# Halving the last six weight grains and pacing them piece by piece

### What is the reference?

```python
x = x + 0.5 * swiglu(rmsnorm(x, ffn1_norm), w_gate1, w_up1, w_down1)     # D_FF = 2816
p = rmsnorm(x, mix_norm) @ w_in                                          # 1536 columns: u, v, z
y_a = gelu(u) * (causal W_s @ headnorm(gelu(v)) + b)                     # 8 heads, chunks of 128
y_b = pool_mixer(z, pool_w, pool_scale)                                  # windows 2, 4, 8, 16
x = x + concat(y_a, y_b) @ w_out
x = x + 0.5 * (silu(h @ w_gate2) * (h @ w_up2)) @ w_down2                # h = rmsnorm(x, ffn2_norm)
out = rmsnorm(x, final_norm)
```

### Which lines change?

Grains 70 to 74 (the last six without the very last) are laid out and loaded as two contiguous halves of 1024 elements per partition; the last keeps its four pieces. TensorE waits for each half by itself. The 14 pieces are paced among themselves: from the fifth on, a piece is issued when the piece four before it has landed in full. The first four wait for whole grains 67, 68, 68 and 69. The wait for a free slot stays.

```diff
-PIECED = {LAST - 1: (1024, 1024), LAST: (768, 768, 256, 256)}
+HALVES_FROM = LAST - 5
+PIECED = {n: (GRAIN // 2, GRAIN // 2) for n in range(HALVES_FROM, LAST)}
+PIECED[LAST] = (768, 768, 256, 256)
+PIECES = [(n, i) for n in range(HALVES_FROM, LAST + 1) for i in range(len(PIECED[n]))]
+PIECES_AHEAD = 4
...
-                if n >= PACED:
+                if PACED <= n < HALVES_FROM:
                     sp.wait_ge(*loaded(n - AHEAD))
...
                 for i, width in enumerate(PIECED[n]):
+                    at = PIECES.index((n, i))
+                    if at < PIECES_AHEAD:
+                        sp.wait_ge(*loaded(HALVES_FROM - AHEAD + (at + 1) // 2))
+                    else:
+                        sp.wait_ge(piece_loaded[PIECES[at - PIECES_AHEAD]], 16)
                     sp.dma_start(w_raw[:, n % RING, lo:lo + width], piece_of(n, lo, width)).then_inc(
                         piece_loaded[n, i], 16)
```

### Where does the old version spend its time?

The page is one execution under the profiler, slowest core; times in us unless marked ns, Lnnn a source line. Parts: engine busy times, 40 slices in busy tenths (PEclk is TensorE's granted clock), DMA queues, the critical chain, the costliest instruction groups (busy, mean ns, idle before and its releaser), DMA issues.

```text
span 251.0 us, 3790 instructions; the slowest of 8 cores (249.1 to 251.0 us)
## 1 busy us (share of the span) xinstructions
PE 221.5 (88%) x1688; PEld 172.5 (69%) x1688; DVE 36.5 (15%) x98; ACT 20.4 (8%) x43; POOL 5.8 (2%) x15
## 2 busy tenths in 40 slices
PE   0199999999999999999999999979999966965773
PEld 0199999999999999899999497523333313533442
DVE  0112001111111002131112124220111101100001
ACT  2010000000000000000000220210111101000002
POOL 1001000000010000000000020000000000000000
PEclk9999999999999999999999999999999999999998
DMA  6999999999999999999999999999999999999991
GB/s 119 295 354 346 333 347 334 345 337 346 321 348 347 334 317 332 336 341 341 336 339 349 337 347 343 338 351 329 328 317 321 328 339 339 342 349 350 328 324 46
DMA packets 12580, 81.27 MB, mean 324 GB/s; under 512 B 1554, under 2 KB 2066, under 8 KB 3092
## 3 DMA queue, kind: packets, MB, share of 16 engines
q1 hardware_dynamic: 11988, 80.41, 94.9%
q10 hardware_dynamic: 576, 0.62, 1.1%
HBM read 80.77 MB, written 0.26 MB: 323 GB/s over the span
## 4 chain that ended last, share of the span: by engine, by line
PE 65%; issue 28%; DMA 4%; DVE 1%; SPq 0%; POOLq 0%; POOL 0%; ACT 0%; ACTq 0%
PE ps L312 32%; PE ps L325 16%; PE ps L335 7%; DMA w_raw<-in_stream 4%; PE ps L428 3%; PE ps L411 3%; PE ps L290 1%; PE ps L402 1%; PE ps L472 0%; PE ps L441 0%; SPq L250 0%; DVE xm L564 0%; DVE x_own L708 0%; PE ps L476 0%; PE ps L449 0%
## 5 line engine op out<-in xcount | busy, mean ns | idle before, releaser
L312 PE MATMUL ps<-xm,w_raw 128*128 128x128 f32 x704 | 81.8, 280 | 11.3 <-DMA w_raw<-in_stream 11.3
L312 PEld LDWEIGHTS ps<-xm,w_raw 128*128 128x128 f32 x704 | 81.4, 197 | 11.3 <-issue 11.3
L335 PE MATMUL ps<-w_raw,xm 128*64 128x512 f32 (+1 forms) x224 | 43.4, 536 | 5.2 <-DMA w_raw<-in_stream 4.4
L325 PE MATMUL ps<-hidden,w_raw 128*128 128x128 f32 x352 | 41.1, 277 | 0.0
L325 PEld LDWEIGHTS ps<-hidden,w_raw 128*128 128x128 f32 x352 | 39.9, 192 | 0.8 <-issue 0.8
L335 PEld LDWEIGHTS ps<-w_raw,xm 128*64 128x64 f32 x224 | 15.4, 137 | 28.6 <-issue 18.8
L335 PE MATMUL ps<-w_raw,hidden 128*64 128x128 f32 (+1 forms) x176 | 21.8, 385 | 8.1 <-DMA w_raw<-in_stream 7.9
L335 PEld LDWEIGHTS ps<-w_raw,hidden 128*64 128x64 f32 x176 | 12.1, 136 | 17.4 <-issue 9.8
L564 DVE TENSOR_TENSOR gated<-ps,r_wide 128x256 f32<-128x256 f32 x11 | 4.7, 425 | 57.8 <-PE ps L312 57.7
L526 ACT ACTIVATE gated<-gated 128x256 f32<-128x256 f32 x11 | 4.6, 417 | 77.7 <-DVE gated L564 77.7
L570 DVE SCALAR_TENSOR_TENSOR h_own<-ps,half_r,gated 64x512 f32<-64x512 f32 (+1 forms) x6 | 4.3, 711 | 32.3 <-ACT gated L549 32.3
(11 more groups left out here) (71 smaller groups left out, 62.0 us busy)
## 6 DMA issues: line engine op xcount, KB each, us to landing
w_raw<-in_stream SPq DMA_DIRECT2D x73, 1024.0 KB, 9.3
w_raw<-in_stream SPq DMA_DIRECT2D x2, 512.0 KB, 7.9
w_raw<-in_stream SPq DMA_DIRECT2D x2, 384.0 KB, 7.6
w_raw<-in_stream SPq DMA_DIRECT2D x1, 640.0 KB, 9.6
x_win<-in_x ACTq DMA_DIRECT2D x2, 256.0 KB, 8.1
w_raw<-in_stream SPq DMA_DIRECT2D x3, 128.0 KB, 7.3
w_raw<-in_stream SPq DMA_DIRECT2D x1, 256.0 KB, 6.8
w_pool<-in_pool SPq DMA_DIRECT2D x1, 256.0 KB, 9.6
```

The lines of the kernel that those rows point to most:

```text
L312: last = nc.tensor.matmul(ps[:, GU_BANK[g % 2], cut], block_of(n, KD * side + k), xm[:, k, :], start=k == 0, stop=k == KD - 1)
L325: last = nc.tensor.matmul(ps[:, DOWN_BANK[j % 2], 0:P], block_of(n, i % BLOCKS), hidden[:, b, :], start=b == 0, stop=b == FB - 1)
L335: made = nc.tensor.matmul(ps[rows, bank, 0:width], stat, span(n, lo + e * apart, width), start=first, stop=last)
```

### What were the times without the change?

| what | before |
|---|---|
| time, median of 3 runs | 253.95 us (253.6 to 254.3) |
| span of the profiled execution, slowest core | 251.0 us |
| spans of the eight cores | 249.1 to 251.0 us |
| granted TensorE clock, by core | 0.989 to 1.000 |
| TensorE busy (matmuls) | 221.5 us, 88% |
| the stream's DMA queue, share of 16 engines | 94.9% |
| read from HBM by this core | 80.77 MB, 323 GB/s over the span |

### Did it help?

Change in run time: +0.32%.

The changed kernel takes 254.46 us, the median of 20 runs, and the kernel before 253.45 us in 20 runs beside it. The ratio is 1.0032, with a 95% interval of 1.0018 to 1.0046, so about 0.8 us slower. The ratios and the means of spans given from here on compare fast executions alone, while the medians count the few slow ones too, so a difference of two medians can be some tenths larger or smaller. (The median of 253.95 us shown above was of three runs.)

A forecast was written before the change was run, and what follows sets the result against it. The prediction took the weight stream as the limit. Gains of 0.25 us from transfers and 0.4 us from piled-up work, less 0.3 us for smaller packets, summed to -0.35 us: 253.6 us, range 252.5 to 254.7.

The forecast's parts named there:

- only the last few microseconds to move: At the stream's end: the bytes stay the same, so only the last few microseconds can move.
- two grains under way are still about 6 us of transfer, which I expect to keep the queue full: In the weight stream's pacing: about 6 us of transfer under way was expected to keep the queue full.
- The gain that was forecast from the engines drifting less apart: Transfers at the tail, 243 to 245 us: less drift among 16 DMA engines recovers half of about 0.5 us, 0.25 us.
- The gain of 0.4 us from TensorE starting half a grain earlier: TensorE at the end: earlier starts pay where work is piled up, up to 1 us on core 5, 0.4 us mean.
- The cost of the smaller packets: Weight loads, 4 MB more in halves: a third of a 7% lower rate over some 12 us loses 0.3 us.
- The drop from 349 to 325 GB/s: DMA rate from 233 to 239 us, earlier pieces under way: 7% less, part of it the end itself.
- The way to the other side: Weight stream: two grains too few, or whole 7% from packets; 254.8 us; slower by over 0.3% had chance 0.22.
- the 0.4 us for the gaps: In the slower case, gaps in the weight stream add a further 0.4 us.
- the 0.8 us for packets: In the slower case, 12 us of stream take 0.8 us longer, the whole 7% belonging to smaller packets.

### Why was the prediction wrong?

The forecast was 0.35 us faster than a time before of 253.95 us, 253.6 us. The kernel became about 0.8 us slower (1.0032, interval 1.0018 to 1.0046; 254.46 against 253.45 us). The absolute time lies in the range of 252.5 to 254.7 us, but the direction is wrong.

**The main cause is that the stream had two grains under way where it had three.** With the same halves of the last six grains and three grains under way again, the kernel took 253.24 us against 253.29 before (1.0006, interval 0.9982 to 1.0031), and the mean span of a core, 249.96 us before and 250.97 with the change, was 250.23: some 0.7 us of the 1.0 went. With the last 32 grains in halves, three grains under way gave 255.66 us and four half grains 259.31 us, 1.4% apart through the pacing alone; six half grains gave 256.40 us. And the kernel before, no load of it changed but the last 32 grains issued at two back, took 265.63 us, 4.6% more, while the rate from 150 to 190 us fell from 338 to 300 GB/s. The price in the change itself: 3.6 us for 32 grains is 0.11 us a grain, 0.7 us for six, of the 0.8 us measured. It takes effect as a lower rate over the whole stretch, 321 and not 336 GB/s from 220 to 240 us on the mean of the cores; the prediction had allowed only the last few microseconds to move.

**The step that failed: "two grains under way are still about 6 us of transfer, which I expect to keep the queue full".** It weighed the queue in mean bytes. Two things were left out. First, at the moment of an issue the piece waited for has just landed, so the cover is one piece less than the number: three half grains, 4.7 us at 3.1 us a grain. Second, landed means landed on the slowest of sixteen engines, and the first and last of the sixteen landings of a load are 2.4 us apart on the mean of the kernel before. What is left to the engine furthest ahead when the next load is issued was measured from the landing events, from 150 to 190 us: 3.6 us with three whole grains, 3.0 us with four half grains and 1.9 us with two whole ones. The smallest time from an issue to a landing in these profiles, of the output store, is 1.8 to 1.9 us, so by that measure a new load often comes too late with two whole grains. The DMA share follows in the same order, 0.996, 0.978 and 0.946, and so do the times, 253.3, 259.3 and 265.6 us. That the short lead empties the engines is read from this order and from single cases. One is core 0 of the changed kernel: one engine was 5.0 us behind on the last whole grain, six of the others had finished all that was issued when the next piece went out, the DMA share fell to 0.79 from 226 to 233 us, and the last piece landed at 247.59 us where the other cores had theirs at 243.9 to 246.3.

The Trainium skill, page "DMA: Bandwidth & Descriptors", section "Why a DMA increments its semaphore by 16 and not by 1", says that the engines of a DMA finish independently and that only the full 16 means the data has landed. The trace agrees: sixteen landings per load, the first and the last 2.4 us apart on the mean.

**A smaller part came by TensorE's clock, which the prediction left out.** In the profiled execution of the changed kernel the granted clock fell to 0.5 for 3.4 us on four of eight cores after 230 us, and from the last landing to the end a core needed 5.79 us on the mean where it was 5.44. The mean clock over all executions is 0.992 with the change, 0.994 before and 0.994 with the halves under the old pacing, so the extra falls too came with the two grains under way. What they cost on the median was not isolated.

**The gain that was forecast from the engines drifting less apart, 0.25 us, did not come.** The landings of a load do come closer together (1.4 us apart with two whole grains under way), but probably because the fast engines wait, and that run is the slowest of all.

**The gain of 0.4 us from TensorE starting half a grain earlier did not come either.** It was read from a core whose matmuls ran on with hardly a wait, with 3.14 us of work behind the last wait shown. But on every core of the kernel before, that one too, the span ends 5.4 to 5.5 us after the last piece lands. On that core it landed at 245.32 us and the matmuls ended at 246.00: the row of 24 matmuls from 242.86 us on holds the last landing inside it, and hid that the end followed it. No work was piled up that the halves could remove. With the halves alone the time was the same as before, and with the full change but TensorE starting as before it was 254.78 us (1.0034, interval 1.0002 to 1.0067), as slow as the change. The Trainium skill, page "Perfetto Trace Analysis", section "DMA Optimizations", says that splitting may let a task end sooner if the DMA engines are generally idle. Here they were not, with a share of 1.00 on core 1 from 226 to 233 us before, and no run shows a gain from splitting.

**The cost of the smaller packets, 0.3 us, was about right, from a poor source.** The drop from 349 to 325 GB/s before, of which a third was charged, belongs mostly to other things: half grains with full engines, from 150 to 190 us, cost 2% of the rate and not 7. The dose gives the size: 30 more grains in halves cost 2.1 us (1.0082), 0.07 us a grain, about 0.3 us for the four that the change halves anew. The run with the six halves alone, under the old pacing, gives the same size, 0.3 us more in the mean span of a core, though its median could not resolve it. That it is the packets which cost this in the last 20 us is not shown: with 32 grains in halves the rate from 220 to 240 us was 335 GB/s, against 336 before, and the loss stood earlier, from 150 to 190 us, with 331 against 338.

**The way to the other side was named with its mechanism** (two grains are too few) and put at 254.8 us, but had a chance of only 0.22. The 254.8 us was the forecast of 253.6 plus 0.8 us for packets and 0.4 us for gaps, which counts the 0.3 us of packets already in the forecast twice; by its own terms it is 254.5 us. Against the runs, the 0.4 us for the gaps was too low, with 0.7 us measured, and the 0.8 us for packets too high.

### What carries over to other kernels?

When a stream that is bound by its transfers is paced by landings, count what is still under way on the fastest engine at the moment of the issue: the depth, less the piece just landed, less the distance between the first and the last landing of one load. Here three whole loads became four halves, and the lead of the fastest engine fell from 3.6 to 3.0 us. A test by dose is cheap and clear: shorter pacing over the last six grains cost 0.3%, barely outside the noise, and over the last 32 it cost 1.4% in halves and 4.6% in whole grains.
Before counting a saving from an earlier start of the consumer, check on each core how long after the last landing the span ends; if that is the same everywhere, there is nothing to save.

### What did the runs show of the hardware?

- Two whole 1 MB loads under way against three, per core, on eight cores that all stream: 300 against 338 GB/s, with a DMA share of 0.946 against 0.996. The share falls by 5% and the rate by 11%, so the packets also took longer by the record; why stays open.
- Halves of 4 KB per partition against whole grains of 8 KB, at the same depth: 331 against 338 GB/s from 150 to 190 us, 2% less with full engines, but 335 against 336 from 220 to 240 us, where TensorE waits for the stream. Why the two stretches differ stays open.
- The clock fell from 1.0 to 0.5 for 3.4 us at a time while the last grains came in. Ahead of it TensorE had short bursts of matmuls with waits between them, 2.1 us on core 4 of the changed kernel and 2.25 us on core 2 with the halves under the old pacing; 24 matmuls then took 4.49 us and not 3.14, and a core's tail up to 7.0 us and not 5.4. The mean clock of a core over the executions (those below 0.95 left out) was 0.994 before, 0.994 and 0.993 with the last six and the last 32 grains in halves and three under way, and with two under way 0.992 over the last six, 0.989 over the last 32 in halves and 0.987 over the last 32 whole. So the falls go with the shorter pacing, and the halves are not needed for them.
